# Four mLSTM heads taken in two interleaved pairs, prepared and finished by groups of four chunks

## Chip, cores and metric

The kernel runs on the 8 cores of one Trainium2 chip. Each core computes one of the 8 batch elements, with no traffic between cores. The metric is the device time of the slowest core in microseconds (us).

## What is computed

One decoder layer with three groups of heads that read the same input, an output projection over all of them, and a LayerNorm.

```python
proj = x @ w_in                                   # x: 2048 x 1024 for each batch element
x_m, z_m, q_a, k_a, v_a, z_a, q_c, z_c = split(proj)
x_conv = silu(causal_conv(x_m))                   # mLSTM: 4 heads of 256
q, k, v = blockdiag(x_conv), blockdiag(x_conv), blockdiag(x_m)
i_pre, f_pre = gates([q, k, v])
# for each head, over the sequence, with a state C (256 x 256) and n (256):
#   h = (decayed q C + masked, weighted (q k^T) v) / max(|den|, ...)
#   C, n = decay * C + k^T v, ...
out_m = (head_norm(h) * g + skip * x_conv) * silu(z_m)
out_a = moba_attention(q_a, k_a, v_a) * silu(z_a)
out_c = memory_attention(q_c, mem) * silu(z_c)
y = layer_norm(alpha * x + [out_m, out_a, out_c] @ w_out)
```

The change lies in the mLSTM heads, from `q, k, v` to `out_m`.

## The kernel before

The program is a list of operations for each engine (PE, ACT, DVE, POOL, SP). `S.add` appends an operation to its engine's list and works out semaphore waits from the keys that it reads and writes; an engine runs its list in the order in which it was written. A PSUM bank has one key, `('ps', b)`, and a reader of a bank counts as a writer too, so two readers of one bank go one after the other. `S.barrier()` makes all engines wait for everything so far, DMAs included.

The work is in stages with barriers between: input projection and the MoBA attention, memory attention, the rest of the projection, convolution and gates, the **mLSTM stage** (lines 748 to 881), and the output projection with LayerNorm. All activations stay in SBUF: `xc` is the convolved input, `xm` the input to the convolution, `cat` the concatenated gated output, which holds the SiLU gate until it is multiplied in.

The mLSTM stage takes the four heads one after the other. The 2048 tokens are 16 chunks of 128, in four groups of four chunks.

- `setup(h)` prepares a head for all 16 chunks. 16 matmuls of 512 columns give queries and keys with features on partitions (`qTh`, `kTh`), over banks 0 to 3, evacuated in turns by DVE (L298) and ACT (L296) through `copy_evac`. For each chunk four matmuls of 128 columns put scaled keys and values, tokens on partitions, in one bank of 4 to 7; one engine evacuates the keys and the other the values (L774 and L776, or L236 and L779). Then `xc` of the head is scaled by the skip weight (L785, two operations of 2048 columns). For head 3 the load of `w_out` into `wo` is issued on POOL before that; `wo` lies where `xm` was.
- `p1_front(h, i)` has the two matmuls of the scores of chunk i and the two of its state increment. It is written one chunk ahead of `p1_rest`.
- `p1_rest(h, i)`: DVE masks and weights the scores into `Sm` (L804) and updates the two halves of the state `C32` (L812); ACT casts them to `Cbf` (L815); PE adds three matmuls of 257 columns into bank 2; ACT copies the total to `tot32` (L822).
- `p1_stats(i)`: mean and variance of a total on DVE (L825, L826).
- `batch(h)`: once a head, six small DVE operations of 16 columns (L835 to L841) with a square root on ACT between, for the normalisation of all 16 chunks.
- `pass2_group(h, g4)`: four normalisations on ACT (`hnb`, L236), eight transposes on PE into bank 3 (L854), two operations on DVE (L859: times the norm weight, plus the skip), two products with the gate on POOL (L863).

```python
        for h in range(4):
            setup(h)
            p1_front(h, 0)
            for i in range(16):
                if h > 0 and i % 4 == 0:
                    pass2_group(h - 1, i // 4)
```

So a head's normalised output is written into the next head's loop, and the last head's four groups come after all loops.

Of the kernel before, what the change touches and what calls it, by code (L numbers as in the profile page):

```python
# [13 lines left out]
P = 128  # L14
# [123 lines left out]
def build_nc(debug=False):  # L138
# [37 lines left out]
    with ExitStack() as es:  # L176
# [571 lines left out]
        S.add('pool', lambda e: e.memset(vaug[:, :, 256:258], 1.0), [], ['vones'])  # L748
        allxm = [('xm', c, j) for c in range(8) for j in range(4)]
        absd, mcl, v2, rstd, nmr = sm[0:5]  # L750

        def setup(h):
            c0 = 2 * h
            for dc in range(2):
                c = c0 + dc
                for j in range(4):
                    sl = slice(j * 512, (j + 1) * 512)
                    b = next_bank(0, 4)
                    mm(ps[b][:], wqb[:, c, :], xc[:, c, sl], True, True, ['wqb', ('xc', c, j)], [('ps', b)])
                    copy_evac(qTh[:, dc, sl], ps[b][:], [('ps', b)], [('qTh', j)])  # L760
                    b = next_bank(0, 4)
                    mm(ps[b][:], wkb[:, c, :], xc[:, c, sl], True, True, ['wkb', ('xc', c, j)], [('ps', b)])
                    copy_evac(kTh[:, dc, sl], ps[b][:], [('ps', b)], [('kTh', j)])
            for i in range(16):
                col = i * 4 + h
                b = 4 + (i % 4)
                for dc in range(2):
                    mm(ps[b][:, dc * P:(dc + 1) * P], xc[:, c0 + dc, i * P:(i + 1) * P], wkb[:, c0 + dc, :], True, True,
                       ['wkb', ('xc', c0 + dc, i // 4)], [('ps', b)])
                for dc in range(2):  # L770
                    mm(ps[b][:, 256 + dc * P:256 + (dc + 1) * P], xm[:, c0 + dc, 3 + i * P:3 + (i + 1) * P], wvb[:, c0 + dc, :], True, True,
                       ['wvb', ('xm', c0 + dc, i // 4)], [('ps', b)])
                if i % 2 == 0:
                    S.add('dve', lambda e, i=i, b=b, col=col: e.tensor_scalar(khat_tm[:, i, :], ps[b][:, 0:256], khat[:, col:col + 1], None, ALU.mult),  # L774
                          [('ps', b), 'khat'], [('khat_tm', i)])
# [4 lines left out]
            if h == 3:  # L780
                for q4 in range(4):
                    dma('pool', wo[:, 4 * q4:4 * q4 + 4, :], w_out_v[:, 4 * q4:4 * q4 + 4, :], [], [('wo', q4)] + (allxm if q4 == 0 else []))
# [212 lines left out]
```

How the kernel before makes its waits and increments, by code:

```python
                def body(engine, ops=ops):  # L126
                    for waits, fn, inc in ops:
                        for k, v in waits:
                            engine.wait_ge(sem[k], v)
                        if fn is not None:
                            ins = fn(engine)
                            ins.then_inc(sem[inc[0]], inc[1])
```

## Time and profile before

| | us |
|---|---|
| median of 3 runs | 1083.53 (1083.37 to 1085.13) |
| the profiled execution, its time | 1084.72 |
| its span on the slowest core (core 0) | 1082.9 |
| spans of the 8 cores | 1066.6 to 1082.9 |

The profile is one execution, seen on the slowest core. PE is the matmul engine and PEld its weight load, DVE the vector engine, ACT the scalar engine, POOL GpSimd, SP the queue of DMAs. Line numbers are those of the kernel; many matmuls share line 233, and many ACT operations line 236, since helpers record them. In a timeline a row is one or more operations merged: start, length, engine, line, operation, output and input, count, and in brackets how long the engine had been idle and what ended that. `arena` is the one SBUF tensor in which nearly all buffers lie, `ps` the PSUM banks.

### The profile page before, as it was taken

Reading aid. Unit: us, or ns where it says so; the run is one execution under the profiler, and the core shown is the slowest. Engines: PE = TensorE matmul, PEld = TensorE weight load, DVE = VectorE, ACT = ScalarE, POOL = GpSimd, SP = SyncE. Lnnn points to the kernel's source line nnn. Section 1 sums busy time; section 2 is a strip of 40 time slices with the busy share of each in tenths; the row PEclk is TensorE's granted clock in tenths of the full one; section 3 lists DMA queues with packets and bytes.
Section 4 is the critical chain, followed back from the end, with each engine's and each line's share of the span. In section 5 each row is a group of like instructions: output and inputs, shape, how many; then the busy total and the mean of one; then the engine's idle time right before and its main releaser. Section 6 shows DMA issues by size and latency. Waiting matters only on the chain.

```text
span 1082.9 us, 13509 instructions; the slowest of 8 cores (1066.6 to 1082.9 us)
## 1 busy us (share of the span) xinstructions
PE 826.4 (76%) x3785; PEld 361.7 (33%) x3785; DVE 501.5 (46%) x1060; ACT 411.8 (38%) x807; POOL 183.5 (17%) x154
## 2 busy tenths in 40 slices
PE   1799955678989988799599896666565666479994
PEld 0344422222323323343244353432233323234442
DVE  2565564545555541046110200485675767635542
ACT  0311114444444433276023362454555545602221
POOL 6233320000000000000100000000210202236665
PEclk9899979889999978899799998686655565579998
DMA  9950040000000005400620100000000009024442
GB/s 122 152 78 1 1 62 16 1 1 1 1 1 1 1 1 72 65 1 1 107 39 1 50 13 1 1 2 1 2 1 1 1 1 156 1 97 156 156 156 97
DMA packets 29768, 43.72 MB, mean 40 GB/s; under 512 B 5888, under 2 KB 22400, under 8 KB 29568
## 3 DMA queue, kind: packets, MB, share of 16 engines
q0 software_dynamic: 23488, 23.33, 15.0%
q1 hardware_dynamic: 6208, 19.53, 5.2%
q8 instruction: 33, 0.54, 0.2%
q14 instruction: 39, 0.32, 0.1%
HBM read 56.75 MB, written 8.39 MB: 60 GB/s over the span
## 4 chain that ended last, share of the span: by engine, by line
PE 65%; DVE 11%; ACT 10%; issue 8%; DMA 4%; POOL 1%; DVEq 1%; ACTq 0%; POOLq 0%
PE ps L233 63%; ACT arena L236 8%; DMA arena<-w_in 2%; DVE arena L812 2%; PE ps L854 2%; DVE arena L859 1%; DVE arena L804 1%; DVE arena L825 1%; DMA arena<-w_kv 1%; ACT arena L822 1%; DVE arena L774 1%; DVE arena L537 1%; DMA arena<-pos 1%; DVE arena L779 1%; ACT arena L815 1%
## 5 line engine op out<-in xcount | busy, mean ns | idle before, releaser
L233 PE MATMUL ps<-arena 128*128 128x512 bf16 (+6 forms) x3248 | 737.2, 374 | 185.3 <-DMA arena<-w_in 50.0
L233 PEld LDWEIGHTS ps<-arena 128*128 128x128 bf16 (+2 forms) x3248 | 318.7, 107 | 566.4 <-issue 312.5
L236 ACT ACTIVATE arena<-ps 128x512 bf16<-128x512 f32 (+1 forms) x274 | 155.7, 595 | 233.2 <-PE ps L233 218.0
L236 ACT ACTIVATE arena<-arena 128x256 bf16<-128x256 f32 (+6 forms) x138 | 85.2, 654 | 115.7 <-DVE arena L913 90.7
L530 DVE TENSOR_TENSOR arena<-arena 128x512 f32<-128x512 f32 x112 | 77.4, 691 | 47.5 <-ACT arena L236 40.3
L298 DVE CAST arena<-ps 128x512 bf16<-128x512 f32 (+2 forms) x59 | 35.7, 611 | 125.1 <-PE ps L233 123.9
L815 ACT CAST arena<-arena 128x257 bf16<-128x257 f32 x120 | 47.7, 409 | 66.1 <-DVE arena L812 53.7
L863 POOL TENSOR_TENSOR arena<-arena 128x512 bf16<-128x512 f32 x32 | 36.3, 1156 | 203.0 <-DVE arena L859 203.0
L296 ACT CAST arena<-ps 128x512 bf16<-128x512 f32 (+2 forms) x59 | 30.4, 521 | 93.8 <-PE ps L233 86.4
L233 PE MATMUL ps<-triAB,ident 128*128 128x512 bf16 (+1 forms) x181 | 65.1, 365 | 0.7 <-ACT arena L420 0.7
L368 POOL TENSOR_TENSOR arena<-arena 128x512 bf16<-128x512 f32 x32 | 40.6, 1268 | 81.9 <-DVE arena L367 81.9
L239 POOL DMA_DIRECT2D arena<-w_kv x2 | 1.8, 878 | 294.8 <-issue 268.0
L812 DVE SCALAR_TENSOR_TENSOR arena<-arena,ps 128x257 f32<-128x257 f32 x112 | 48.6, 476 | 0.4 <-ACT arena L822 0.3
L920 POOL TENSOR_TENSOR arena<-arena 128x1024 f32<-128x1024 f32 x16 | 37.6, 2351 | 45.7 <-ACT arena L236 45.7
L854 PE MATMUL ps<-ident,arena 128*128 128x128 bf16 x128 | 20.9, 275 | 31.8 <-ACT arena L236 24.6
L909 DVE SCALAR_TENSOR_TENSOR arena<-arena,ps 128x512 f32<-128x512 f32 x32 | 22.0, 688 | 46.7 <-PE ps L233 46.7
L859 DVE SCALAR_TENSOR_TENSOR arena<-ps,normg_s,arena 128x512 f32<-128x512 bf16 x32 | 24.0, 751 | 37.7 <-PE ps L233 28.1
L365 DVE TENSOR_TENSOR arena<-ps,arena 128x512 f32<-128x512 f32 x32 | 22.1, 692 | 39.0 <-PE ps L233 36.8
L547 DVE TENSOR_TENSOR arena<-arena 128x512 f32<-128x512 f32 x16 | 11.1, 693 | 59.5 <-ACT arena L236 59.5
L921 POOL TENSOR_TENSOR arena<-arena 128x1024 f32<-128x1024 f32 x16 | 37.6, 2350 | 2.4 <-POOL arena L920 0.2
L233 PE MATMUL ps<-arena,esel 8*128 8x512 bf16 (+1 forms) x96 | 37.4, 389 | 0.0
L703 DVE TENSOR_SCALAR arena<-ident,convw_s 128x128 bf16<-128x128 bf16 x32 | 7.5, 254 | 60.0 <-ACT arena L236 57.4
(108 smaller groups left out, 514.4 us busy)
## 6 DMA issues: line engine op xcount, KB each, us to landing
arena<-w_in POOLq DMA_DIRECT2D x9, 1024.0 KB, 16.3
arena<-x SPq DMA_DIRECT2D x16, 512.0 KB, 4.2
y<-arena SPq DMA_DIRECT2D x16, 512.0 KB, 2.9
arena<-xT POOLq DMA_DIRECT2D x4, 1024.0 KB, 38.2
arena<-w_out POOLq DMA_DIRECT2D x4, 1024.0 KB, 18.2
arena<-w_kv POOLq DMA_DIRECT2D x2, 1024.0 KB, 10.0
arena<-pos POOLq DMA_DIRECT2D x1, 1024.0 KB, 7.7
arena<-w_in POOLq DMA_DIRECT2D x4, 256.0 KB, 11.6
```

Source lines behind the costliest of these rows:

```text
L233: S.add('pe', lambda e: e.matmul(out, lhsT, rhs, start=start, stop=stop), reads, writes)
L236: S.add(eng, lambda e: e.activation(out=out, in_=in_, func=func, **kw), reads, writes)
L298: S.add('dve', lambda e: e.tensor_copy(dst_ap, src_ap), reads, writes)
L368: S.add('pool', lambda e: e.tensor_tensor(dst[:, c, sl], rt1[:, k, :], rt2[:, k, :], ALU.add), [('rt1', k), ('rt2', k, 0), ('rt2', k, 1)], ...
L530: S.add('dve', lambda e, ke=ke, fi=fi: e.tensor_tensor(Esum[:, fi, :], Esum[:, fi, :], Ebuf[:, ke, :], ALU.add), [('E', ke), ('Esum', fi)] ...
L812: S.add('dve', lambda e, dc=dc, bD=bD: e.scalar_tensor_tensor(C32[:, dc, 0:257], C32[:, dc, 0:257], gdec[:, col:col + 1], ps[bD][:, 0:257] ...
L815: S.add('act', lambda e, dc=dc: e.copy(Cbf[:, i % 2, dc, 0:257], C32[:, dc, 0:257]), [('C32', dc)], [('Cbf', i % 2, dc)])
L854: S.add('pe', lambda e, ci=ci, ec=ec, sl_=sl_: e.transpose(pTb[:, sl_], hnb[:, kb, ci, ec * P:(ec + 1) * P], ident[:]), [('hnb', kb, ci), ...
L859: S.add('dve', lambda e, ec=ec, c=c, pv=pv: e.scalar_tensor_tensor(tg[:, ec, :].rearrange("p (ci t) -> p ci t", ci=4), pv, normg[:, c:c + ...
L863: S.add('pool', lambda e, ec=ec, c=c: e.tensor_tensor(cat[:, c, gsl], tg[:, ec, :], cat[:, c, gsl], ALU.mult), [('tg', ec), ('cat', c, g4) ...
L920: S.add('pool', lambda e, k=k: e.tensor_tensor(yb[:, k, :], yb[:, k, :], lngb, ALU.mult), [('yb', k), 'lngb'], [('yb', k)])
L921: S.add('pool', lambda e, k=k: e.tensor_tensor(yb[:, k, :], yb[:, k, :], lnbb, ALU.add), [('yb', k), 'lnbb'], [('yb', k)])
```

## The change

Heads 0 and 1 run through the 16 chunks together, then heads 2 and 3. Within a chunk each part is written for the first head and then for the second. Queries, keys and values are prepared for one group of four chunks at a time in double-buffered tiles, as 20 items (for each head four of query or key, four of key and value for one chunk, two scalings of `xc`, now 512 columns each). The items of the next group are written in portions of five at the end of each chunk of the present one; those of the first group come ahead of the loop. Their matmuls use banks 6 and 7 in turn (`aux_bank`). A head has three banks: one for scores and total together, two for the state. The scores of a chunk are no longer written a chunk ahead. At the end of a group `group_out` runs for each head: the small operations, now four columns wide, and the normalised output of that group, transposes in banks 6 and 7. The load of `w_out` is issued at chunk 12 of the second pair.

```diff
-        def setup(h):
-        def p1_front(h, i):
-        def p1_rest(h, i):
-        def p1_stats(i):
-        def batch(h):
-        def pass2_group(h, g4):
...
+        def aux_bank():
+            aux_rr[0] += 1
+            return 6 + (aux_rr[0] % 2)
+
+        def prep_items(pair, g):
+            its = []
+            gs = g % 2
...
+                for (wbd, wname, dst, dname) in ((wqb, 'wqb', qT3, 'qT'), (wkb, 'wkb', kT3, 'kT')):
+                    for dc in range(2):
...
+                            b = aux_bank()
+                            mm(ps[b][:], wbd[:, c, :], xc[:, c, gsl], True, True, [wname, ('xc', c, g)], [('ps', b)])
+                            copy_evac(dst[:, (s_ * 2 + dc) * 2 + gs, :], ps[b][:], [('ps', b)], [(dname, s_, dc, gs)])
...
+                for ci in range(4):
...
+                        b = aux_bank()
...
+                        if ci % 2 == 0:
+                            S.add('dve', lambda e: e.tensor_scalar(khat3[:, k_, :], ps[b][:, 0:256], khat[:, col:col + 1], None, ALU.mult),
+                                  [('ps', b), 'khat'], [('khat3', s_, gs, ci)])
+                            S.add('act', lambda e: e.copy(vaug3[:, k_, 0:256], ps[b][:, 256:512]), [('ps', b)], [('vaug3', s_, gs, ci)])
+                        else:
+                            act(khat3[:, k_, :], ps[b][:, 0:256], AF.Copy, [('ps', b), 'khat'], [('khat3', s_, gs, ci)], scale=khat[:, col:col + 1])
+                            S.add('dve', lambda e: e.tensor_copy(vaug3[:, k_, 0:256], ps[b][:, 256:512]), [('ps', b)], [('vaug3', s_, gs, ci)])
...
+                for dc in range(2):
+                    def f(c=c0 + dc):
+                        S.add('dve', lambda e: e.tensor_scalar(xc[:, c, gsl], xc[:, c, gsl], skipv[:, c:c + 1], None, ALU.mult),
+                              [('xc', c, g), 'skipv'], [('xc', c, g)])
...
+        def step_front(s_, h, i):
...
+            bA = 3 * s_
             for dc in range(2):
...
+                mm(ps[bA][:, 0:P], kT3[:, qi, tsl], qT3[:, qi, tsl], dc == 0, dc == 1, [('kT', s_, dc, gs), ('qT', s_, dc, gs)], [('ps', bA)])
+
+        def step_sm(s_, h, i):
...
+            S.add('dve', lambda e: e.scalar_tensor_tensor(Smv[:, s_, :], ps[bA][:, 0:P], w_s[:, col:col + 1], triT[:], ALU.mult, ALU.mult),
...
+        def step_state(s_, h, i):
+            if i == 15:
+                return
...
+                bD = 3 * s_ + 1 + dc
...
+        def step_out(s_, h, i):
...
+            mm(ps[bA][:, P:P + 257], Smv[:, s_, :], vaug3[:, k_, 0:257], True, i == 0, [('Sm', s_), ('vaug3', s_, gs, ci), 'vones'], [('ps', bA)])
...
+            S.add('act', lambda e: e.copy(tot3[:, t_, :], ps[bA][:, P:P + 257]), [('ps', bA)], [('tot', s_, gs, ci)])
+
+        def step_stats(s_, i):
...
+        def group_out(s_, h, g):
...
+            S.add(V, lambda e: e.scalar_tensor_tensor(absd, dn_v, -1.0, dn_v, ALU.mult, ALU.max), tk_, [('absd', s_)])
+            S.add(V, lambda e: e.tensor_tensor(mcl, absd, einv_g, ALU.max), [('absd', s_), 'einv'], [('mcl', s_)])
+            S.add(V, lambda e: e.tensor_tensor(v2, mcl, mcl, ALU.mult), [('mcl', s_)], [('v2', s_)])
+            S.add(V, lambda e: e.scalar_tensor_tensor(v2, v2, LN_EPS, var_v, ALU.mult, ALU.add), [('v2', s_), ('mv', s_, gs)], [('v2', s_)])
+            act(v2, v2, AF.Sqrt, [('v2', s_)], [('v2', s_)])
+            S.add(V, lambda e: e.reciprocal(rstd, v2), [('v2', s_)], [('rstd', s_)])
+            S.add(V, lambda e: e.scalar_tensor_tensor(nmr, mean_v, -1.0, rstd, ALU.mult, ALU.mult), [('mv', s_, gs), ('rstd', s_)], [('nmr', s_)])
+            gsl = slice(g * 512, (g + 1) * 512)
+            bX = aux_bank()
+            pTb = ps[bX][:].bitcast(BF16)
...
+        for it_ in prep_items(0, 0):
+            it_()
+        for pair in range(2):
+            pend = []
             for i in range(16):
...
+                if ci == 0:
+                    if g < 3:
+                        pend = prep_items(pair, g + 1)
+                    elif pair == 0:
+                        pend = prep_items(1, 0)
...
+                if pair == 1 and i == 12:
+                    for q4 in range(4):
+                        dma('pool', wo[:, 4 * q4:4 * q4 + 4, :], w_out_v[:, 4 * q4:4 * q4 + 4, :], [], [('wo', q4)] + (allxm if q4 == 0 else []))
+                heads = [(s_, 2 * pair + s_) for s_ in range(2)]
+                for s_, h in heads:
+                    step_front(s_, h, i)
+                for s_, h in heads:
+                    step_sm(s_, h, i)
+                for s_, h in heads:
+                    step_state(s_, h, i)
+                for s_, h in heads:
+                    if ci > 0:
+                        step_stats(s_, i - 1)
+                for s_, h in heads:
+                    step_out(s_, h, i)
+                n_emit = (len(pend) + (3 - ci)) // (4 - ci)
+                for _ in range(n_emit):
+                    pend.pop(0)()
+                if ci == 3:
+                    for s_, h in heads:
+                        step_stats(s_, i)
+                    for s_, h in heads:
+                        group_out(s_, h, g)
```

The rest of `group_out` is `pass2_group` with these names, and the operations inside the step functions are those of `p1_front`, `p1_rest` and `p1_stats`.

## Rows read from the trace of the kernel before

**Rows 1.** Table of stretches: busy us (operations) by engine, granted clock, DMA share, GB/s
```profile
685.80:955.30 269.50, 159.01 (x880) 79.14 (x880) 179.48 (x472) 141.85 (x349) 39.63 (x37) 0.61 0.10 17
...
685.80:708.10 22.30, 15.25 (x88) 7.17 (x88) 13.24 (x26) 10.63 (x24) 0.13 (x1) 0.65 0.00 1
```

**Rows 2.** Timeline of one loop step of head 0, weight loads left out
```profile
714.20 0.35 DVE L804 SCALAR_TENSOR_TENSOR arena<-ps,arena,triT 128x128 bf16<-128x128 f32 x1
714.47 0.87 DVE L812 SCALAR_TENSOR_TENSOR arena<-arena,ps 128x257 f32<-128x257 f32 x2
...
714.80 0.95 PE L233 MATMUL ps<-arena 128*128 128x257 bf16 x7 [0.34 <-DVE arena L804]
715.09 0.80 ACT L815 CAST arena<-arena 128x257 bf16<-128x257 f32 x2 [0.60 <-DVE arena L812]
715.25 0.42 DVE L825 BATCH_NORM_STATS2 arena<-arena 128x6 f32<-128x256 f32 x1
...
715.79 0.37 ACT L822 COPY arena<-ps 128x257 f32<-128x257 f32 x1
715.88 0.35 DVE L804 SCALAR_TENSOR_TENSOR arena<-ps,arena,triT 128x128 bf16<-128x128 f32 x1
```

**Rows 3.** Timeline of PE in `setup(0)`, the matmuls of one chunk's keys and values
```profile
697.34 0.59 PE L233 MATMUL ps<-arena 128*128 128x128 bf16 x4 [0.47 <-ACT arena L776]
```

**Rows 4.** Timeline of `setup(0)` where the key and value evacuations begin
```profile
692.75 0.47 DVE L774 TENSOR_SCALAR arena<-ps,arena 128x256 bf16<-128x256 f32 x1
693.31 0.37 ACT L776 CAST arena<-ps 128x256 bf16<-128x256 f32 x1 [0.40 <-DVE arena L774]
693.58 0.48 ACT L236 ACTIVATE arena<-ps,arena 128x256 bf16<-128x256 f32 x1
693.83 0.38 PE L233 MATMUL ps<-arena 128*128 128x128 bf16 x4 [0.75 <-ACT arena L776]
694.16 0.42 DVE L779 CAST arena<-ps 128x256 bf16<-128x256 f32 x1 [0.94 <-ACT arena L236]
694.50 0.47 DVE L774 TENSOR_SCALAR arena<-ps,arena 128x256 bf16<-128x256 f32 x1
```

**Rows 5.** Timeline of the start of `setup(0)`: query and key matmuls, their evacuations
```profile
685.84 2.72 PE L233 MATMUL ps<-arena 128*128 128x512 bf16 x6 [1.36 <-DVE arena L745]
686.53 0.69 DVE L298 CAST arena<-ps 128x512 bf16<-128x512 f32 x1 [1.08 <-PE ps L233]
686.94 0.59 ACT L296 CAST arena<-ps 128x512 bf16<-128x512 f32 x1 [1.56 <-PE ps L233]
```

**Rows 6.** Timeline of the stage's end: `batch(3)` and the last output groups
```profile
937.72 0.15 DVE L835 SCALAR_TENSOR_TENSOR arena<-arena 128x16 f32<-128x16 f32 x1
...
939.77 7.97 ACT L236 ACTIVATE arena<-arena 128x256 bf16<-128x256 f32 x16 [0.73 <-DVE arena L841]
...
942.55 0.75 DVE L859 SCALAR_TENSOR_TENSOR arena<-ps,normg_s,arena 128x512 f32<-128x512 bf16 x1 [2.87 <-PE ps L854]
...
951.59 0.75 DVE L859 SCALAR_TENSOR_TENSOR arena<-ps,normg_s,arena 128x512 f32<-128x512 bf16 x1 [1.33 <-PE ps L854]
...
955.35 9.99 PE L233 MATMUL ps<-arena 128*128 128x512 bf16 x35 [3.94 <-POOL arena L863]
```

**Rows 7.** Timeline of DVE over four steps of head 1 with one `pass2_group`
```profile
784.67 0.34 DVE L804 SCALAR_TENSOR_TENSOR arena<-ps,arena,triT 128x128 bf16<-128x128 f32 x1
...
794.30 0.75 DVE L859 SCALAR_TENSOR_TENSOR arena<-ps,normg_s,arena 128x512 f32<-128x512 bf16 x1 [2.86 <-PE ps L233]
...
795.89 0.34 DVE L804 SCALAR_TENSOR_TENSOR arena<-ps,arena,triT 128x128 bf16<-128x128 f32 x1
```

**Rows 8.** Groups by line and form: count, busy us, mean ns, idle before
```profile
L785 DVE TENSOR_SCALAR arena<-arena,skip_s 128x2048 bf16<-128x2048 bf16 x8 | 5.8, 763 | 0.0
```

**Rows 9.** POOL's timeline at the issue of `w_out`; table of stretches where DMA traffic ends
```profile
890.91 3.19 POOL L239 DMA_DIRECT2D arena<-w_out  x4 [26.28 <-PE ps L233]
...
916.00:918.00 2.00, 1.37 (x8) 0.65 (x8) 0.80 (x2) 0.33 (x1) 0.08 (x1) 0.50 0.29 53
```

More of the change, by code:

```diff
@@ new lines, in step_state @@
+        def step_state(s_, h, i):
+            if i == 15:
+                return
+            g, ci = i // 4, i % 4
+            gs = g % 2
+            col = i * 4 + h
+            k_ = (s_ * 2 + gs) * 4 + ci
+            for dc in range(2):
+                bD = 3 * s_ + 1 + dc
+                mm(ps[bD][:, 0:257], khat3[:, k_, dc * P:(dc + 1) * P], vaug3[:, k_, 0:257], True, True,
+                   [('khat3', s_, gs, ci), ('vaug3', s_, gs, ci), 'vones'], [('ps', bD)])
+            for dc in range(2):
+                bD = 3 * s_ + 1 + dc
+                cv = C32v[:, s_ * 2 + dc, 0:257]
+                if i == 0:
+                    S.add('dve', lambda e, cv=cv, bD=bD: e.tensor_copy(cv, ps[bD][:, 0:257]), [('ps', bD)], [('C32', s_, dc)])
+                else:
+                    S.add('dve', lambda e, cv=cv, bD=bD: e.scalar_tensor_tensor(cv, cv, gdec[:, col:col + 1], ps[bD][:, 0:257], ALU.mult, ALU.add),
+                          [('C32', s_, dc), ('ps', bD), 'gdec'], [('C32', s_, dc)])
+                S.add('act', lambda e, cv=cv, dc=dc: e.copy(Cbfv[:, (s_ * 2 + i % 2) * 2 + dc, 0:257], cv), [('C32', s_, dc)], [('Cbf', s_, i % 2, dc)])
@@ L861, in pass2_group @@
                     xc[:, c, gsl].rearrange("p (ci t) -> p ci t", ci=4), ALU.mult, ALU.add),
[L862 removed]
+                    [('ps', bX), 'normg', ('xc', c, g)], [('tg', ec)])
                 S.add('pool', lambda e, ec=ec, c=c: e.tensor_tensor(cat[:, c, gsl], tg[:, ec, :], cat[:, c, gsl], ALU.mult),
[L864 to L878 removed]
@@ L879, in build_nc @@
-        for g4 in range(4):
-            pass2_group(3, g4)
+                      [('tg', ec), ('cat', c, g)], [('cat', c, g)])
+        for it_ in prep_items(0, 0):
+            it_()
+        for pair in range(2):
+            pend = []
+            for i in range(16):
+                g, ci = i // 4, i % 4
+                if ci == 0:
[3 more added lines that the diff above has]
+                        pend = prep_items(1, 0)
+                    else:
+                        pend = []
+                if pair == 1 and i == 12:
[21 more added lines that the diff above has]
+                        group_out(s_, h, g)
+            if pair == 1:
+                pass
```

170 lines of the change are left out of this document (70 added, 100 removed).

## The prediction

> **What bounds the kernel now.** I read the table of stretches first, to see how long the edited stage is and whether an engine is full in it [rows 1]; then the timeline of one loop step, to see what sets its length [rows 2], then those of the preparation [rows 3 to 5] and of the output part [rows 6, 7] for their links, the by-form list for one operation that the change cuts up [rows 8], and the landing of the one load that moves [rows 9].
>
> The stage runs from 685.8 to 955.3 us, 269.5 of the 1082.9 us span. In it DVE is busy 179.5 us, PE 159.0, ACT 141.9, at a granted clock of 0.61 [rows 1]: no engine is full. It is three kinds of time laid end to end.
>
> - A loop step: DVE starts L804 at 714.20 and the next one at 715.88, with its own work (L804, two L812, L825, L826) end to end between [rows 2]. So 1.68 us a step, DVE-bound; 64 steps are 107 us.
> - Preparation: 22.3 us for head 0, of which DVE is busy 13.2 [rows 1]. A DVE and an ACT operation on one bank take turns (L774, L776, L236, L779), and DVE waits 0.94 us for ACT [rows 4].
> - Output: from 784.67 to 795.89 there are four steps and one `pass2_group`, 11.22 us [rows 7]; minus 4 x 1.68 that is 4.5 us, DVE waiting 2.86 of it. Twelve of these are 54 us. The last four of them and the last `batch` are 937.72 to 955.35, 17.6 us [rows 6].
>
> 107 + 4 x 22.3 + 54 + 17.6 = 268, so this account holds the stage. A gain has to come from putting one kind of time under another.
>
> **Where the change leaves things.** Each engine still runs its list in order, and `S.add` appends in emission order. For a step of two heads (call it a pair step) DVE gets: two operations of the kind of L804, four of L812, two pairs of L825 and L826, then the evacuations of five preparation items. PE gets fronts, states, outs, then the five items' matmuls. ACT gets four casts, two copies of the total, then evacuations. The preparation is therefore behind the core of the step on all three, and the next step's first DVE operation is behind the preparation. Nothing of one head stands beside a wait of the other except inside the core, and there DVE was full already.
>
> **A pair step's core**, from its first L804 at 0. DVE spacings are 0.27 (L804), 0.39 (L812: 0.78 for two), 0.63 (L825 with L826, 715.25 to 715.88) [rows 2]: the L812 start at 0.54, 0.93, 1.32, 1.71, DVE is free at 2.1 without stats (first step of a group) and 3.38 with them. ACT's first cast starts 0.62 after its L812, a cast takes 0.35 to 0.40, the copies follow (L815 pair to L822 0.70) [rows 2], at 0.27 from one ACT operation to the next [rows 4]: copies at 2.70 and 2.97, ACT free at 3.24. PE begins 0.25 after L804 ends, and seven matmuls take 0.95 at the higher clock [rows 2]; the six of the two outs at half of it are 1.6, so PE comes to the items at about 2.25. The core costs what two steps cost before (2 x 1.68 = 3.36): nothing gained.
>
> **Preparation.** Banks 0 to 5 hold scores, totals and states, so the items share 6 and 7; before, query/key items rotated over four banks and key/value items over the other four. The third item's matmul now waits for the first item's evacuation. Links from rows: evacuation end to PE 0.15, DVE to ACT and back 0.09 to 0.10 [rows 4]; a 512-column matmul 0.45 (2.72 for six), its evacuation begins 0.24 after it ends and takes 0.69 on DVE, 0.59 on ACT [rows 5]; the four matmuls of a key/value item 0.59 [rows 3].
>
> - Steps with four query/key items and one key/value item. With stats: DVE 3.38 to 4.07, PE 4.22 to 4.67, DVE 4.9 to 5.6, PE 5.7 to 6.3, DVE 6.5; the next operation starts 0.1 before this one of 0.47 ends (as 694.16 and 694.50 show [rows 4]): next step at 6.9. Without stats the first evacuation starts at 2.75, when its matmul is ready: 6.25.
> - Steps with three key/value items and two skip scalings: ACT 3.24, DVE 3.8 to 4.2 (then the second item's), PE 4.4 to 5.0, ACT 5.16 to 5.64, DVE 5.72, two scalings, next step at 6.4. A scaling of 2048 columns takes 0.763 [rows 8]; one of 512 is not in the trace. From below 0, from above the same 0.65 spacing; I take a quarter of it, 0.16, since the work per column is most of it. Four a group on the path, eight groups: the ends are 32 x 0.16 = 5 us less and 32 x 0.49 = 16 us more.
>
> A group of four is 6.25 + 6.4 + 6.9 + 6.4 = 25.95 us, then 2 x 0.63 for the stats of its last step: 27.2.
>
> **Output.** `group_out` runs whole for one head, then for the other. On DVE come six small operations (one waits for ACT's square root), then two of L859's kind that wait for ACT's four normalisations and PE's eight transposes; the second head's small operations stand behind the first head's two. From row to row: L835 at 937.72 to the first L236 at 939.77 is 2.05, to L859 at 942.55 is 2.78 [rows 6], from L859 to the next DVE work 794.30 to 795.89 is 1.59 [rows 7]. That is 6.42 a head and 12.84 a group, all on DVE's path. Before, the small chain ran once a head (four times); now sixteen times, four columns wide and not sixteen.
>
> That chain keeps its length at four columns: its operations of 0.15 us stand in a 2.05 us chain because each waits for the last [rows 6]. The Trainium skill (VectorE: DVE Perf Modes, the section on the TRN2 errata) prices a DVE operation on SBUF at 58 cycles of 0.96 GHz plus its columns and a ScalarE one at 224 of 1.2 GHz: by that, an estimate, six of 65 ns and one of 190 ns, 0.58 us for the chain; the sum below would be 16 x 1.47 = 23.5 us lower. The rows show start-to-start times that contradict it for dependent operations, and I go by them.
>
> **The sum.** The first group's preparation has nothing to hide under: four query/key items on two banks are two turns of 0.45 + 0.24 + 0.69 + 0.15 = 1.53, the first key/value matmuls and their lag 0.8, two turns of 1.75 (692.75 to 694.50 [rows 4]), so 7.3 us a head, 14.6. Seven groups with preparation: 7 x (27.2 + 12.84) = 280.3. The last group has none; its step is then a round trip (copy of the total ends at 3.07, PE 0.15 later, front 0.25, DVE 0.24 later: 3.7), three of them 11.1, the last step without state 3.45, output 12.84 with the last POOL part (951.59 to 955.35, 3.76 in place of 1.59 [rows 6]) 15.0: 29.6. Together 324.5 us against 269.5: 55 us longer. The profiled execution took 1084.7 us, so 1139.7; it stood 1.2 us above the median of 1083.5, which gives **1139 us**.
>
> The load of `w_out` costs nothing if it lands before the last group ends. Its first issue was at 890.91, DMA traffic ends within 916 to 918 [rows 9], so 26 us. It is now issued behind the last POOL multiplies of the third group, about 1.6 us into the last group, and lands at about 28 of 29.6. The cover is 1.6 us; each us more is on the path through the barrier. The output projection after the stage stays as it is.
>
> **Bounds.** The matmul terms above are those of the lower level, 1.2 GHz. Rows with 0.38 for a key/value item [rows 4] against 0.59 [rows 3] show the higher level: per group two 512-column matmuls would halve (0.22 each) and four key/value quartets on the chain would save 0.2 each, 1.2 us, 10 us in all. With the scalings (-5, +16) the forecast's own range is 1124 to 1155.
>
> **Rivals.**
> - *The two heads fill each other's waits.* Then DVE's busy time is the bound: 179.5, and twelve more small chains of six at 0.15 us, 11, and a tail of 3.8: 194, that is 75 us less, 1008. It decides itself where DVE has independent work in its list behind a waiting operation. The 90 us in which DVE was idle speak for it; the order of its list, read above, speaks against it, at the items and at both outputs. The Trainium skill (Perfetto Trace Analysis, Optimization Strategy) says that interleaving stretches with different bounds may help; this rival is that rule come true. Chance 0.05.
> - *The preparation alone is hidden*, down to its DVE spacings: per group four casts of 0.69, four of 0.47, four of 0.42, four scalings, 7.0 us in place of 25.95 - 12.2 = 13.7. 7 x 6.7 = 47 us less: 1092, and 1082 with the higher clock too. It needs evacuations to be ready when DVE comes to them, so the two banks refilled in under 0.3 us; rows say 0.15 + 0.45 + 0.24. Chance 0.10, of which 0.03 ends faster.
> - *More goes wrong at the edges*: the scalings cost as before in full and `w_out` lands 4 us late: 1139 + 16 + 2.4, 1157. It turns on the 512-column scaling (over 0.5 us) and a landing over 28 us after issue. Nothing in the rows says so. Chance 0.07.
>
> **How the numbers follow.** The forecast has 0.78. Its own range is 1124 to 1155, and a link missed on every pair step's path (0.15 us, 32 times, 5 us) can push it over either end, so I put 0.7 of its 0.78 within 1115 to 1158; with the third rival and the part of the second above 1105, the range for 8 in 10 is 1105 to 1158. A change of 0.2% (2.2 us) is about what a measurement of this kernel can tell from none. Faster: 0.05 + 0.03 = 0.08. Same: 0.02, the middle of the second rival. Slower: 0.90.
>
> **What would show it.** In the changed kernel's trace: groups of about 40 us from the first operation of L804's kind in a group to that of the next group; 6.2 to 6.9 us for a pair step; 6.4 us for one head's output, DVE idle about 2.8 of it; DVE's small chain sixteen times at about 2 us; stage about 325 us with DVE busy about 190 to 200 (under 0.62 of it); granted clock there 0.5 to 0.6; the next stage unchanged at 128 us. The prediction is wrong if DVE is over 80% busy in the stage, if evacuations follow each other on DVE without gaps, or if the small chain takes under 1 us.

## The result and the profile after

The changed kernel takes 1142.63 us (median of 8 runs, 1139.27 to 1144.05) against 1083.54: a ratio of 1.054 (95% interval 1.0525 to 1.0554). The forecast was 1139, slower. The profiled execution took 1142.12 us, with a span of 1140.6 on its slowest core, core 6.

The table of stretches after, for core 6 (start and end, length, then the busy time of PE, PEld, DVE, ACT and POOL with their instructions, granted clock, DMA share, GB/s). The rows are the whole stage, the preparation ahead of the loop, the last group, and the stage that follows.

```profile
684.60:1013.30 328.70, 156.96 (x880) 86.68 (x880) 201.80 (x568) 144.55 (x361) 39.35 (x37) 0.58 0.08 14
684.60:699.70 15.10, 9.85 (x48) 4.64 (x48) 7.14 (x16) 5.42 (x12) 0.13 (x1) 0.50 0.00 1
983.30:1013.30 30.00, 12.11 (x60) 6.17 (x60) 17.48 (x53) 11.75 (x30) 9.12 (x10) 0.50 0.88 140
1013.30:1140.60 127.30, 112.86 (x512) 50.58 (x512) 55.69 (x128) 23.10 (x32) 75.11 (x32) 0.94 0.42 141
```

The stage went from 269.5 us [rows 1] to 328.7, 59.2 longer; the execution as a whole got 57.4 longer. PE has the same 880 matmuls, DVE 96 more instructions and 22 us more work. But DVE's idle time rose from 90.0 to 126.9 us, so 37 of the 59 us are new waiting. DVE is 61% busy: still no engine is full.

Which waits grew is seen by line and form over the stage (busy in all and mean ns of one, then DVE's idle time before them and what ended it). Before:

```profile
L298 DVE CAST arena<-ps 128x512 bf16<-128x512 f32 x32 | 21.8, 691 | 4.9 <-PE ps L233 3.7 <-DVE arena L298 1.0
L779 DVE CAST arena<-ps 128x256 bf16<-128x256 f32 x32 | 13.6, 425 | 30.1 <-ACT arena L236 30.1
L859 DVE SCALAR_TENSOR_TENSOR arena<-ps,normg_s,arena 128x512 f32<-128x512 bf16 x32 | 24.0, 751 | 37.7 <-PE ps L233 28.1 <-PE ps L854 6.9 <-DVE arena L859 2.6
```

And after, where L799 and L804 do what L774 and L779 did, and L902 what L859 did:

```profile
L298 DVE CAST arena<-ps 128x512 bf16<-128x512 f32 x32 | 22.1, 691 | 16.0 <-PE ps L233 16.0
L799 DVE TENSOR_SCALAR arena<-ps,arena 128x256 bf16<-128x256 f32 x32 | 15.4, 481 | 13.1 <-PE ps L233 13.0
L804 DVE CAST arena<-ps 128x256 bf16<-128x256 f32 x32 | 13.6, 425 | 22.5 <-ACT arena L236 22.5
L902 DVE SCALAR_TENSOR_TENSOR arena<-ps,normg_s,arena 128x512 f32<-128x512 bf16 x32 | 24.0, 751 | 50.3 <-PE ps L897 25.9 <-PE ps L233 21.6 <-DVE arena L902 2.7
```

In the preparation DVE waited 35.0 us (L774 waited for nothing) and now waits 51.6, so 16.6 more. In the outputs it waited 37.7 and now waits 50.3, so 12.6 more. Most of what remains is in the small chains, four before and sixteen now.

The DVE timeline of one group, at the first DVE operation of each pair step (L825 does after what L804 did before [rows 2]), from the second group's start to the third's:

```profile
740.79 0.60 DVE L825 SCALAR_TENSOR_TENSOR arena<-ps,arena,triT 128x128 bf16<-128x128 f32 x2
...
746.52 0.60 DVE L825 SCALAR_TENSOR_TENSOR arena<-ps,arena,triT 128x128 bf16<-128x128 f32 x2
...
752.86 0.60 DVE L825 SCALAR_TENSOR_TENSOR arena<-ps,arena,triT 128x128 bf16<-128x128 f32 x2
...
759.63 0.60 DVE L825 SCALAR_TENSOR_TENSOR arena<-ps,arena,triT 128x128 bf16<-128x128 f32 x2
...
781.38 0.34 DVE L825 SCALAR_TENSOR_TENSOR arena<-ps,arena,triT 128x128 bf16<-128x128 f32 x1
```

The first three steps take 5.73, 6.34 and 6.77 us; the fourth, with both outputs, makes the group 40.6. Why a step is so long is seen at its end, in the timeline of the group before:

```profile
714.73 0.69 DVE L298 CAST arena<-ps 128x512 bf16<-128x512 f32 x1
715.57 1.01 PE L233 MATMUL ps<-arena 128*128 128x512 bf16 x2 [1.35 <-DVE arena L298]
...
716.26 0.69 DVE L298 CAST arena<-ps 128x512 bf16<-128x512 f32 x1 [0.84 <-PE ps L233]
...
717.79 0.48 DVE L799 TENSOR_SCALAR arena<-ps,arena 128x256 bf16<-128x256 f32 x1 [0.84 <-PE ps L233]
...
718.19 0.60 DVE L825 SCALAR_TENSOR_TENSOR arena<-ps,arena,triT 128x128 bf16<-128x128 f32 x2
```

The cast of 714.73 frees its bank at 715.42, PE refills it 0.15 later, and DVE stands 0.84 us for it; then once more. The next step's first operation starts the moment the list lets it: nothing stood between.

Both outputs at a group's end, from the DVE timeline (L882 to L888 are the small chain, four columns wide; L902 the operation of L859's kind [rows 6]; L906 the POOL products):

```profile
731.63 1.62 DVE L902 SCALAR_TENSOR_TENSOR arena<-ps,normg_s,arena 128x512 f32<-128x512 bf16 x2 [2.80 <-PE ps L897]
...
733.16 0.54 DVE L882 SCALAR_TENSOR_TENSOR arena<-arena 128x4 f32<-128x4 f32 x1
733.81 1.01 DVE L883 TENSOR_TENSOR arena<-arena 128x4 f32<-128x4 f32 x1
...
739.19 0.75 DVE L902 SCALAR_TENSOR_TENSOR arena<-ps,normg_s,arena 128x512 f32<-128x512 bf16 x1 [2.98 <-PE ps L233]
```

The first head's output waits 2.80 us for the transposes, the second's 2.98; neither fills the other's wait. The second head's output takes 7.63 us (733.16 to 740.79) where the first head's takes 6.26 in the last group (997.41 to 1003.67): its L882 and L883 are slow, and why is seen in the last group, POOL and DVE together:

```profile
1002.97 2.26 POOL L906 TENSOR_TENSOR arena<-arena 128x512 bf16<-128x512 f32 x2 [15.07 <-DVE arena L902]
1003.00 0.75 DVE L902 SCALAR_TENSOR_TENSOR arena<-ps,normg_s,arena 128x512 f32<-128x512 bf16 x1 [0.18 <-DVE arena L902]
1003.67 0.47 DVE L882 SCALAR_TENSOR_TENSOR arena<-arena 128x4 f32<-128x4 f32 x1
1004.24 1.01 DVE L883 TENSOR_TENSOR arena<-arena 128x4 f32<-128x4 f32 x1
```

Two POOL products of 1.13 us each end at about 1004.10 and 1005.23. L882 ends at 1004.14 and L883 at 1005.25, each with the product that ran beside it.

The scaling that the change cuts up, by form (busy in all, mean ns of one, idle before):

```profile
L808 DVE TENSOR_SCALAR arena<-arena,skip_s 128x512 bf16<-128x512 bf16 x32 | 9.7, 346 | 0.0
```

A quarter of the columns takes 346 ns where all took 763 [rows 8].

The load of `w_out` in the last group, and the first matmul behind the stage:

```profile
984.85 3.05 POOL L239 DMA_DIRECT2D arena<-w_out  x4
...
1009.63 0.75 DVE L902 SCALAR_TENSOR_TENSOR arena<-ps,normg_s,arena 128x512 f32<-128x512 bf16 x1 [2.98 <-PE ps L897]
...
1010.52 2.26 POOL L906 TENSOR_TENSOR arena<-arena 128x512 bf16<-128x512 f32 x2 [5.29 <-DVE arena L902]
...
1013.35 3.15 PE L233 MATMUL ps<-arena 128*128 128x512 bf16 x7 [3.91 <-DMA arena<-w_out]
```

The last of its four transfers, from issue to landing, in the chain of work that ended last:

```profile
987.13 25.91 DMA arena<-w_out
```

The wait of 3.91 us is put down to the load, but from L902 at 1009.63 to PE it is 3.72 us, and 3.76 before from the same operation [rows 6], where POOL ended it. The load landed at 1013.04, 28.2 us after its first issue and 0.26 after POOL's last product ended (1012.78). Its cover is used up, and it cost nothing that these rows show.

### The profile page after: what moved, and what is told of

It is laid out like the page before. It is cut to its first block, busy times and chain, and to the rows that moved or that the text cites. A ratio compares the mean times of both kernels' runs of the same rounds, so it can differ in the third digit from the quotient of the medians.

```text
span 1140.6 us, 13583 instructions; the slowest of 8 cores (1124.0 to 1140.6 us)
## 1 busy us (share of the span) xinstructions
PE 822.1 (72%) x3785; PEld 366.9 (32%) x3785; DVE 524.3 (46%) x1156; ACT 414.5 (36%) x819; POOL 183.3 (16%) x154
## 4 chain that ended last, share of the span: by engine, by line
PE 62%; DVE 13%; ACT 9%; issue 7%; DMA 6%; POOL 1%; DVEq 1%; ACTq 0%; POOLq 0%
PE ps L233 60%; ACT arena L236 6%; DMA arena<-w_out 2%; DMA arena<-w_in 2%; PE ps L897 2%; DVE arena L298 2%; DVE arena L845 1%; DVE arena L902 1%; ACT arena L863 1%; DVE arena L868 1%; DVE arena L825 1%; DVE arena L883 1%; ACT arena L847 1%; DMA arena<-w_kv 1%; DMA arena<-pos 1%
## 5 line engine op out<-in xcount | busy, mean ns | idle before, releaser
L233 PE MATMUL ps<-arena 128*128 128x512 bf16 (+6 forms) x3248 | 729.9, 376 | 183.7 <-DMA arena<-w_in 50.6
L233 PEld LDWEIGHTS ps<-arena 128*128 128x128 bf16 (+2 forms) x3248 | 324.2, 108 | 553.9 <-issue 295.4
L236 ACT ACTIVATE arena<-arena 128x256 bf16<-128x256 f32 (+6 forms) x150 | 88.0, 617 | 174.6 <-DVE arena L979 69.4
L298 DVE CAST arena<-ps 128x512 bf16<-128x512 f32 (+2 forms) x59 | 36.1, 611 | 133.3 <-PE ps L233 133.3
L897 PE MATMUL ps<-ident,arena 128*128 128x128 bf16 x128 | 23.8, 288 | 95.4 <-ACT arena L236 90.3
L906 POOL TENSOR_TENSOR arena<-arena 128x512 bf16<-128x512 f32 x32 | 36.2, 1152 | 288.8 <-DVE arena L902 288.8
L847 ACT CAST arena<-arena 128x257 bf16<-128x257 f32 x120 | 47.1, 409 | 51.6 <-DVE arena L845 46.3
L902 DVE SCALAR_TENSOR_TENSOR arena<-ps,normg_s,arena 128x512 f32<-128x512 bf16 x32 | 24.0, 751 | 50.3 <-PE ps L897 25.9
L845 DVE SCALAR_TENSOR_TENSOR arena<-arena,ps 128x257 f32<-128x257 f32 x112 | 46.2, 476 | 0.1
L897 PEld LDWEIGHTS ps<-ident,arena 128*128 128x128 bf16 x128 | 8.8, 104 | 110.0 <-issue 110.0
L365 DVE TENSOR_TENSOR arena<-ps,arena 128x512 f32<-128x512 f32 x32 | 22.1, 692 | 38.7 <-PE ps L233 36.5
```

The costliest lines, as they stand in the source:

```text
L233: S.add('pe', lambda e: e.matmul(out, lhsT, rhs, start=start, stop=stop), reads, writes)
L236: S.add(eng, lambda e: e.activation(out=out, in_=in_, func=func, **kw), reads, writes)
L298: S.add('dve', lambda e: e.tensor_copy(dst_ap, src_ap), reads, writes)
L845: S.add('dve', lambda e, cv=cv, bD=bD: e.scalar_tensor_tensor(cv, cv, gdec[:, col:col + 1], ps[bD][:, 0:257], ALU.mult, ALU.add), [('C32', ...
L847: S.add('act', lambda e, cv=cv, dc=dc: e.copy(Cbfv[:, (s_ * 2 + i % 2) * 2 + dc, 0:257], cv), [('C32', s_, dc)], [('Cbf', s_, i % 2, dc)])
L897: S.add('pe', lambda e, ci=ci, ec=ec, sl_=sl_: e.transpose(pTb[:, sl_], hnb[:, ci, ec * P:(ec + 1) * P], ident[:]), [('hnb', ci), 'ident'] ...
```

## The experiments

Each was compared with the kernel before on its own chip. The length of the stage is read from the slowest core's trace in the same way each time; it was 269.5 before and 328.7 after, and in the kernel before it differs by less than 1 us between the eight cores. Four undo or copy one part of the change, and six ask what interleaving is worth when the order of the lists is right.

**The kernel before, its preparation on two banks of each kind (b_two_banks).**

```diff
-                    b = next_bank(0, 4)
+                    b = next_bank(0, 2)
...
-                b = 4 + (i % 4)
+                b = 4 + (i % 2)
```

> The kernel before, with the preparation of a head on two banks for queries and keys and two for keys and values (four and four before). Theory (the preparation grew since it has two banks): a turn of two query/key items goes from 0.86 us to 1.52, eight turns a head, four heads: 21 us longer, about 1105 us; DVE waits 0.84 us before each L298. Rival (the taking turns of DVE and ACT on a key/value bank sets the pace, banks don't matter): within 2 us of 1083.5.

Measured: 1106.36 us, ratio 1.0217 (1.0188 to 1.0246); stage 293.2, 23.7 longer. Its timeline in head 0's preparation:

```profile
681.32 0.69 DVE L298 CAST arena<-ps 128x512 bf16<-128x512 f32 x1 [1.08 <-PE ps L233]
682.15 1.01 PE L233 MATMUL ps<-arena 128*128 128x512 bf16 x2 [0.52 <-DVE arena L298]
682.84 0.69 DVE L298 CAST arena<-ps 128x512 bf16<-128x512 f32 x1 [0.84 <-PE ps L233]
```

The turn of 1.52 us and the wait of 0.84 are those of the changed kernel, in a kernel without pairs. The loss comes with two banks: DVE's waits before L298 are 25.6 us in all, against 4.9 before.

**The kernel before, its small chain four times a head, four columns wide (b_smalls4).**

```diff
-        def batch(h):
+        def batch(h, g):
...
+                    if i % 4 == 0:
+                        batch(h, i // 4 - 1)
             p1_stats(15)
-            batch(h)
+            batch(h, 3)
```

> The kernel before, with the chain of small operations run for each group of four chunks (16 times, 4 columns wide) and nothing else moved. Theory (the chain costs its start-to-start length on DVE's path): 12 more chains of 2.05 us, 25 us longer, 1108 us. Rival (small operations cost their short durations and the waits hide beside the other engines): 12 x 0.6, 7 us longer, 1091 us.

Measured: 1100.58 us, ratio 1.015 (1.0108 to 1.0192); stage 288.7, 19.2 longer. The DVE timeline of one added chain:

```profile
729.83 0.13 DVE L837 SCALAR_TENSOR_TENSOR arena<-arena 128x4 f32<-128x4 f32 x1
...
731.17 0.18 DVE L842 RECIPROCAL arena<-arena 128x4 f32<-128x4 f32 x1 [0.40 <-ACT arena L236]
...
731.57 0.35 DVE L804 SCALAR_TENSOR_TENSOR arena<-ps,arena,triT 128x128 bf16<-128x128 f32 x1
```

A chain keeps DVE 1.74 us, and twelve more make 20.9. The 2.05 that was expected here is the length up to ACT's first `hnb` [rows 6]; in this run other DVE work stands behind the chain, and 0.3 less is lost.

**The changed kernel, the first head's POOL products behind the second head's small chain (a_pool_later).** They are written behind that chain, with one more key to wait for (the moved lines are abridged); the arithmetic stays.

```diff
-                S.add('pool', lambda e, ec=ec, c=c: ..., [('tg', ec), ('cat', c, g)], ...)
+                late.append(lambda ec=ec, c=c: S.add('pool', ..., [('tg', ec), ('cat', c, g), ('nmr', 1)], ...))
```

> The changed kernel, with the first head's two POOL products of each group made to wait until the second head's small DVE chain is through. Theory (the chain's second operation takes 1.01 us and not 0.17 for the second head because POOL's products run beside it): it returns to 0.17, about 1.25 us a group, 7 groups (the last one is held by the w_out load): 9 us faster, 1134 us. Rival (it is slow for another reason, such as its strided input): no change, 1142 us, and the operation stays at 1.0 us.

Measured: 1135.03 us, ratio 1.0482 (1.0448 to 1.0516); stage 320.4, 8.3 shorter. L883 one line at a time, first in the changed kernel and then here (durations in ns: least, median, most):

```profile
L883 DVE TENSOR_TENSOR arena<-arena x16: 165/585/1010, 726.0 to 1004.2; 128x4 f32<-128x4 f32 x16
```
```profile
L883 DVE TENSOR_TENSOR arena<-arena x16: 164/165/166, 728.3 to 998.5; 128x4 f32<-128x4 f32 x16
```

Before the edit eight of the 16 were slow. All 16 are quick once POOL is elsewhere, so POOL's products had made them slow.

**The changed kernel, the parts of the two outputs written in turn (a_inter):** both small chains, then both heads' normalisations and transposes, then both pairs of L902's kind.

```diff
                     for s_, h in heads:
-                        group_out(s_, h, g)
+                        out_small(s_, h, g)
+                    bXs = []
+                    for s_, h in heads:
+                        out_norm(s_, h, g)
+                        bXs.append(out_tr(s_, h, g))
+                    for s_, h in heads:
+                        out_fin(s_, h, g, bXs[s_])
```

> The changed kernel, with the outputs of the two heads at a group's end written part by part: both small chains, then both heads' normalisations and transposes, then both heads' last DVE operations. Theory (the outputs cost because one head's whole chain stands behind the other's on DVE): a group's output goes from 13.9 us to 9.8, 7 groups, 29 us faster, 1114 us. Rival (ACT's eight normalisations and the chain set the pace in either order): only the second small chain is hidden, 2 us a group, 14 us faster, 1128 us.

Measured: 1109.91 us, ratio 1.0255 (1.0222 to 1.0287); stage 297.9, 30.8 shorter than in the changed kernel. DVE's waits before the last operations of the outputs (L915, which was L902), and the first matmul behind the stage:

```profile
L915 DVE SCALAR_TENSOR_TENSOR arena<-ps,normg_s,arena 128x512 f32<-128x512 bf16 x32 | 24.0, 751 | 25.4 <-PE ps L904 16.9 <-PE ps L233 4.1 <-POOL arena L919 2.6
```
```profile
978.83 2.72 PE L233 MATMUL ps<-arena 128*128 128x512 bf16 x6 [7.70 <-DMA arena<-w_out]
```

The waits fell from 50.3 us to 25.4. In this order no POOL product stands beside a small chain either: L883 takes 165 to 167 ns in all 16, so what a_pool_later won lies within the 30.8. The shorter last group no longer covers the load of `w_out`: POOL's last product ended at 974.73, and PE began 4.1 us later where the changed kernel took 0.57, so some 3.5 us were lost to the load. Two outputs laid end to end were a cost of the order, in waits and beside POOL.

**The changed kernel, outputs put into the next group's steps (a_defer).** Only the small chains stay at the group's end. One head's normalisations stand at the end of chunk 0 and its transposes and L902's kind in chunk 1, the other head's in chunks 2 and 3.

```diff
                     step_front(s_, h, i)
+                if owed and ci % 2 == 1:
+                    bX = out_tr(*owed[0])
...
                     step_state(s_, h, i)
+                if owed and ci % 2 == 1:
+                    out_fin(*owed.pop(0), bX)
```

> The changed kernel, with only the small chains left at a group's end; the four normalisations of each head go to the end of a step of the next group, its transposes and last DVE operations to the middle of the step after. Theory (interleaving pays once another head's work stands in DVE's list where it waited): a group's output falls from 13.9 us to two chains of 1.7 and four operations of 0.7, 7 us less for 7 groups, 3 us more in the last group: 46 us faster, 1096 us. Rival (the normalisations then hold up ACT's casts and copies of the next step by 2 us each, so that it is given back): 7 x 3 us less than that, 1117 us or more.

Measured: 1119.49 us, ratio 1.0328 (1.0302 to 1.0354); stage 306.6, 22.1 shorter than in the changed kernel. The number is the rival's, the cause is not. Its timeline:

```profile
775.06 1.84 PE L904 MATMUL ps<-ident,arena 128*128 128x128 bf16 x8 [1.27 <-ACT arena L236]
...
777.29 1.66 DVE L845 SCALAR_TENSOR_TENSOR arena<-arena,ps 128x257 f32<-128x257 f32 x4 [2.82 <-PE ps L233]
```

The transposes stood ahead of the state matmuls on PE and had to wait for ACT; DVE's state update then waited up to 2.8 us, 12 times in the profile, 32.9 us in all. The rival had put the loss on ACT's lateness; the next run shows that it was the place of the transposes in PE's list.

**The same with the transposes behind the state matmuls and L902's kind behind the stats (a_defer2).**

```diff
                     step_state(s_, h, i)
+                if owed and ci % 2 == 1:
+                    bX = out_tr(*owed[0])
...
                         step_stats(s_, i - 1)
+                if owed and ci % 2 == 1:
+                    out_fin(*owed.pop(0), bX)
```

> As the deferred output in the changed kernel, but the transposes stand behind the state matmuls on PE and not ahead of them, and the last DVE operations behind the stats. Theory (the deferred version lost 2.8 us at each of 14 places because DVE's state update waited for matmuls that stood behind transposes that waited for ACT): the wait is gone but for some 0.8 us, 28 us less, 1092 us. Rival (ACT's normalisations are late in any place): 1115 us or more.

Measured: 1088.97 us, ratio 1.0051 (1.003 to 1.0072); stage 277.5. Moved by those few lines, L902's kind (here L915) finds its transposes done and waits for nothing:

```profile
770.73 0.75 DVE L915 SCALAR_TENSOR_TENSOR arena<-ps,normg_s,arena 128x512 f32<-128x512 bf16 x1
```

The state update's waits, 32.9 us in a_defer, are 0.0 here, with ACT's normalisations in the same place. The stage is 51.2 us shorter than in the changed kernel and 8.0 longer than before, with the pairs kept. This doesn't mean that 51.2 of the 59.2 us were the order of the outputs: the edit also takes out waits for outputs that the kernel before has itself (b_defer below wins 24.4 us there in the same way), and the collision with POOL. What is left against the kernel before are twelve more small chains and the preparation, where DVE still waits 52.1 us (35.0 before).

**The kernel before, one engine for both halves of a key/value bank (b_kv):** DVE for even chunks, ACT for odd ones.

```diff
-                    S.add('act', ... e.copy(vaug[:, i, 0:256], ps[b][:, 256:512]) ...)
+                    S.add('dve', ... e.tensor_copy(vaug[:, i, 0:256], ps[b][:, 256:512]) ...)
                 else:
...
-                    S.add('dve', ... e.tensor_copy(vaug[:, i, 0:256], ps[b][:, 256:512]) ...)
+                    S.add('act', ... e.copy(vaug[:, i, 0:256], ps[b][:, 256:512]) ...)
```

> The kernel before, with both halves of a key/value bank emptied by one engine, DVE for even chunks and ACT for odd ones. Theory (in the preparation the two engines take turns on a bank, 1.75 us for two chunks, of which each waits half): two chunks take about 1.0 us, eight pairs, four heads: 24 us faster, 1059 us. Rival (PE's refill of the bank sets the pace): no change.

Measured: 1055.22 us, ratio 0.9742 (0.9722 to 0.9763); stage 244.0. The DVE timeline of two chunks:

```profile
691.87 0.48 DVE L774 TENSOR_SCALAR arena<-ps,arena 128x256 bf16<-128x256 f32 x1
...
692.79 0.47 DVE L774 TENSOR_SCALAR arena<-ps,arena 128x256 bf16<-128x256 f32 x1
```

Two chunks take 0.92 us where they took 1.75 [rows 4]: the two engines no longer wait for each other at a bank. DVE's waits for ACT in the preparation, 30.1 us in all before, are gone.

**The kernel before, the previous head's output one chunk a step (b_defer).** The normalisation of chunk i+1 stands at the end of step i, the transposes of chunk i-1 at its start, and L859's kind once a group.

```diff
-                if h > 0 and i % 4 == 0:
-                    pass2_group(h - 1, i // 4)
+                if h > 0:
+                    if i == 0:
+                        p2_norm(h - 1, 0)
+                    if i > 0:
+                        p2_tr(h - 1, i - 1)
...
                 p1_rest(h, i)
+                if h > 0:
+                    if i + 1 < 16:
+                        p2_norm(h - 1, i + 1)
+                    if i > 0 and i % 4 == 0:
+                        p2_fin(h - 1, i // 4 - 1)
```

> The kernel before, with a previous head's output put one chunk a step: normalisation of the next chunk at the end of a step, its two transposes at the start of the one after, the last DVE operations once a group. Theory (DVE waits 2.9 us in each of the twelve outputs inside the loops for normalisations and transposes that stand just ahead of it): 12 x 3.0, up to 36 us faster, some of it lost to ACT, which then has 1.67 us of work in a step of 1.68: 1050 us, with DVE spacing of steps at 1.7. Rival (ACT becomes the bound of the step): 48 steps of 1.9 us or more, 12 us given back or more, 1062 us and up.

Measured: 1057.66 us, ratio 0.9752 (0.9717 to 0.9787); stage 245.1, 24.4 shorter. The DVE timeline of four steps and an output:

```profile
770.03 0.35 DVE L804 SCALAR_TENSOR_TENSOR arena<-ps,arena,triT 128x128 bf16<-128x128 f32 x1
...
771.70 0.35 DVE L804 SCALAR_TENSOR_TENSOR arena<-ps,arena,triT 128x128 bf16<-128x128 f32 x1
...
776.10 0.74 DVE L886 SCALAR_TENSOR_TENSOR arena<-ps,normg_s,arena 128x512 f32<-128x512 bf16 x1
...
778.30 0.35 DVE L804 SCALAR_TENSOR_TENSOR arena<-ps,arena,triT 128x128 bf16<-128x128 f32 x1
```

They take 8.27 us in place of 11.22 [rows 7]: L886, which was L859, waits for nothing, and a step between outputs stays at 1.67, so ACT did not become the bound. In none of the twelve outputs does L886 wait for PE, where L859 waited 28.1 us in all; this is less than the 12 x 3.0 that was expected. The gain is smaller still because three of the four small chains now stand right behind an output's last DVE operation, beside POOL's products:

```profile
L836 DVE TENSOR_TENSOR arena<-arena x4: 189/1005/1006, 735.9 to 912.3; 128x16 f32<-128x16 f32 x4
```

It took 186 ns each time in the kernel before. With the operation ahead of it, that gives back 3.6 us of the 28.1.

**Both of these together (b_defer_kv).** The two diffs above, nothing else.

> Both edits of the two runs before this one together. Theory (they lie in different stretches): the gains add, 1083 - 24 - 33, 1026 us. Rival (they meet in the load of w_out or in a queue): less than the sum by 5 us or more.

Measured: 1030.78 us, ratio 0.95 (0.9473 to 0.9528). Its stage in the table of stretches:

```profile
683.70:901.40 217.70, 132.27 (x880) 73.54 (x880) 182.41 (x472) 142.77 (x349) 39.53 (x37) 0.73 0.13 21
```

DVE has nearly the work that it had before, 182.4 us against 179.5 (three small chains beside POOL, as in b_defer), in 217.7 us: 84% busy. The two gains add up (25.5 and 24.4 make 49.9; the stage fell by 51.8). It is the fastest of all, and takes the heads one by one.

**The changed kernel with both kinds of edit (a_defer2_kv):** the sixth experiment, and one engine for each key/value bank.

```diff
-                            S.add('act', ... e.copy(vaug3[:, k_, 0:256], ps[b][:, 256:512]) ...)
+                            S.add('dve', ... e.tensor_copy(vaug3[:, k_, 0:256], ps[b][:, 256:512]) ...)
```

> The same, and each key/value bank emptied by one engine. Theory (the paired order with every output spread and no turns on a bank still has two banks for its preparation and nothing of its own in hand, as a pair step's core is as full of DVE work as two steps): 1.6 us a group and less, 11 us off, 1081 us, about the kernel before, and far from 1031 us, which the same two edits gave without pairs. Rival (pairs do help once the other costs are gone): 1050 us or less.

Measured: 1082.14 us, ratio 0.9973 (0.995 to 0.9996); stage 269.8. Its timeline shows what is left:

```profile
768.37 0.69 DVE L298 CAST arena<-ps 128x512 bf16<-128x512 f32 x1 [0.84 <-PE ps L233]
769.70 0.48 DVE L799 TENSOR_SCALAR arena<-ps,arena 128x256 bf16<-128x256 f32 x1 [0.64 <-PE ps L233]
```

The same two kinds of edit give 1031 us without pairs and 1082 with them. Between the two stages lie 52.1 us. DVE waits 42.7 us in the preparation here and 8.9 in b_defer_kv, which makes 33.8: once the turns at a bank are gone, two banks cost more than the 23.7 of b_two_banks. Twelve more small chains (19.2 in b_smalls4) hold about the rest. The plain loop needs neither. The granted clock differs too (0.61 here, 0.73 there); what it does to the 33.8 is not shown.

## Why the prediction came true, step by step

| step of the forecast | forecast, us | measured, us |
|---|---|---|
| first group's preparation | 14.6 | 15.1 |
| four query/key items, without stats | 6.25 | 5.3 to 5.9 |
| three key/value items, two scalings (second step) | 6.4 | 6.3 to 6.6 |
| four query/key items, with stats | 6.9 | 6.77 |
| output, first head | 6.42 | 6.26, in two groups 6.6 and 7.4 |
| output, second head | 6.42 | 7.5 to 7.9 |
| a group | 40.04 | 39.9 to 41.1 |
| last group | 29.6 | 30.0 |
| stage | 324.5 | 328.7 |

- **The order of the lists decided, as forecast.** Preparation stands behind a step's core and outputs behind each other, so their waits add up. b_two_banks shows the first wait in a kernel without pairs; a_inter halves the second by order alone, and a_defer2 takes most of it away. A group repeats to 1.2 us.
- **Where the 59.2 us come from.** Line by line in the two traces, DVE's waits in the preparation grew by 16.6 us and those in the outputs by 12.6; the small chains by 10.4 of waiting and 20.5 of work, of which some 9 are operations slowed beside POOL; the scalings by 3.9 of work. Smaller changes the other way bring these 64.0 to 59.2. The runs that copy or undo one part give 23.7 for two banks (b_two_banks), 19.2 for twelve more small chains (b_smalls4) and 8.3 for POOL beside DVE (a_pool_later), 51.2 in all, which equals a_defer2's gain only by chance. The 23.7 doesn't carry over whole: DVE waits 25.6 us before L298 in b_two_banks and 16.0 in the changed kernel. No run took the 12.6 of the outputs alone; the last four outputs, 3.0 us apart before (942.55 to 951.59 [rows 6]), could hold part of it, as they now stand as far apart as the others. Nor did any run put the scores back a chunk ahead; a step without preparation takes 3.6 to 3.7 us where two took 3.36.
- **Luck in the number.** The eight pairs of outputs were summed to 104.9 us and took 114.8; all else was summed to 219.6 and took 213.9. The number is within 4.2 of the stage because these two misses nearly cancel, and that is luck.
- **Terms that were mis-sized.** In the outputs, the second head's was 1.1 to 1.5 longer: I had read DVE's and POOL's lists apart, and did not ask what POOL was doing when the second chain ran. Where POOL is elsewhere the three links came as forecast: 1.89 for the small chain up to ACT (767.20 to 769.09) for 2.05, then 2.77 and 1.60 for 2.78 and 1.59. By the price that the Trainium skill states (VectorE: DVE Perf Modes, the section on the TRN2 errata) the chain would have taken 0.58, an estimate; the trace disagrees with its 1.89, and the section says itself that the price falls short of single operations. Outside the outputs, the first steps of a group were up to 1.0 shorter, and the sum for the first group's preparation left out its four scalings. A 512-column scaling takes 0.346 us and moves the next operation by 0.26, not the 0.16 that I took, 0.4 a group; the bounds held it. A quarter was too little: by 0.763 and 0.346, an estimate, some 0.2 us of a scaling don't shrink with its columns.
- **`w_out`**: issued 1.5 us into the last group, landed 29.7 into its 30.0 (forecast 28 of 29.6), at the edge of its cover, as forecast. In a_inter, with a shorter last group, it is late.
- **The first rival** (the heads fill each other's waits) had the right condition: it needs independent work in the list behind a waiting operation. Given that, a_defer2 wins 51 us, and b_defer shows the same rule in one head after the other. The 1008 us of that rival's price were not reached by any run.
- **The second rival** (preparation hidden) fell with the 0.84 us at each refill; the third with the scaling at 0.26. Its other sign did come: the load took 28.2 us from its first issue, over the 28 that it named and the 26 of the forecast, and cost nothing only because POOL's part ended as late.

## What to carry to other kernels

Two independent chains hide nothing of each other while each engine's list has one's wait ahead of the other's work: read the lists, and move the lines, before buying a second set of buffers. Pairs that take six of eight banks put the refill of the other two on the path; here moves of lines in the plain loop, with one engine for each bank, gave 5.0% where the pairs cost 5.4%. When an operation is moved, look also at what POOL is doing at its new place.

## What the runs showed of the hardware, not expected

- DVE operations with both inputs in SBUF (128x4, 0.13 and 0.17 us alone) took 0.47 to 0.54 and about 1.01 us beside POOL's products of SBUF data, and in the last group ended within 0.04 us of them; a DVE operation that reads a PSUM bank and one SBUF tile (L902 at 1003.00) kept its 0.75. It cost about 1.2 us a group. The Trainium skill (SBUF — State Buffer, section "Who interferes with whom") says that a DVE instruction with two SBUF inputs contends with a GpSimd instruction that reads SBUF, that one with at most one SBUF input (outside the modes that use both ports) does not, and that the contention is an exclusive lock. The trace agrees for the two slow operations and for the quick L902, and a_pool_later, with the overlap removed, shows 0.165 us for L883 in all 16. b_defer shows it at 16 columns: 1.005 us for 0.186.
- The granted clock of a stage with the same 880 matmuls went both ways when waits were taken out. Over b_defer_kv's stage, 217.7 us and not 269.5 [rows 1], it was 0.73 in place of 0.61, between the levels of 1.2 and 2.4 GHz, and PE's busy time fell from 159.0 to 132.3 us. Over a_defer2's, 277.5 us and not the changed kernel's 328.7, it was 0.53 in place of 0.58, and PE's busy time rose from 157.0 to 166.9. So a shorter stage alone does not decide the clock; what does is not shown. The row of a_defer2's stage:

```profile
681.80:959.27 277.47, 166.92 (x880) 91.91 (x881) 193.40 (x568) 141.46 (x361) 39.35 (x37) 0.53 0.10 16
```
